# Stick-breaking and retention step on 8 cores: 12 gate units before the tiles and 44 between them

**Trace summary.** The page is one execution under the profiler, slowest core; times in us unless marked ns, Lnnn a source line. Parts: engine busy times, 40 slices in busy tenths (PEclk is TensorE's granted clock), DMA queues, the critical chain, the costliest instruction groups (busy, mean ns, idle before and its releaser), DMA issues.

```text
span 817.7 us, 10609 instructions; the slowest of 8 cores (809.8 to 817.7 us)
## 1 busy us (share of the span) xinstructions
PE 778.4 (95%) x4538; PEld 603.8 (74%) x4538; DVE 455.2 (56%) x450; ACT 350.0 (43%) x334; POOL 22.8 (3%) x53
## 2 busy tenths in 40 slices
PE   1879999999999999989999999999999999999996
PEld 1768988999999996545778778878996554356663
DVE  2846344434796647878547565544111311599986
ACT  5734343244401216667348676656100000166765
POOL 0220000001000000000010000000000000000000
PEclk9999999999999999999999999999999999999998
DMA  8667344535332319999547454446499968999993
GB/s 257 237 184 261 123 155 172 197 127 216 120 149 80 127 53 302 333 346 349 190 166 298 177 204 185 155 165 246 162 333 332 335 205 268 328 307 345 340 344 117
DMA packets 27324, 183.74 MB, mean 225 GB/s; under 512 B 3340, under 2 KB 4108, under 8 KB 5812
## 3 DMA queue, kind: packets, MB, share of 16 engines
q1 hardware_dynamic: 25372, 176.76, 62.0%
q0 software_dynamic: 1184, 4.20, 1.5%
q10 hardware_dynamic: 720, 2.10, 0.7%
HBM read 180.68 MB, written 2.36 MB: 224 GB/s over the span
## 4 chain that ended last, share of the span: by engine, by line
PE 79%; DMA 13%; DVE 3%; ACT 2%; SPq 1%; issue 0%; ACTq 0%; DVEq 0%
PE PS L475 15%; DMA RAW<-w_all 13%; PE PS L632 12%; PE PS L455 8%; PE PS L451 8%; PE PS L452 8%; PE PS L479 7%; PE PS L698 7%; PE PS L647 3%; PE PS L438 3%; DVE LOW L1000 2%; PE PS L507 2%; ACT HIGH L768 2%; PE PS L610 1%; PE PS L653 1%; PE PS L511 1%
## 5 line engine op out<-in xcount | busy, mean ns | idle before, releaser
L1000 DVE TENSOR_TENSOR LOW<-RAW,HIGH 128x2048 fp32r<-128x2048 f32 x121 | 275.6, 2291 | 146.5 <-ACT HIGH L768 145.0
L768 ACT ACTIVATE HIGH<-RAW 128x2048 fp32r<-128x2048 f32 x121 | 230.9, 1916 | 185.7 <-DMA RAW<-w_all 109.4
L475 PE MATMUL PS<-XGH,HIGH 128*128 128x260 f32 x544 | 113.6, 291 | 19.8 <-DVE XGL L1011 19.8
L451 PE MATMUL PS<-HIGH,OWNH 128*72 128x512 f32 x288 | 115.7, 402 | 7.2 <-ACT HIGH L768 7.1
L452 PE MATMUL PS<-HIGH,OWNL 128*72 128x512 f32 x288 | 114.9, 399 | 0.0
L475 PE MATMUL PS<-XGL,HIGH 128*128 128x260 f32 x544 | 111.7, 287 | 0.0
L475 PEld LDWEIGHTS PS<-XGH,HIGH 128*128 128x128 f32 x544 | 86.3, 194 | 21.0 <-ACT HIGH L768 14.1
L475 PEld LDWEIGHTS PS<-XGL,HIGH 128*128 128x128 f32 x544 | 86.1, 194 | 0.0
L455 PE MATMUL PS<-LOW,OWNH 128*72 128x512 f32 x288 | 79.1, 396 | 3.0 <-DVE LOW L1000 3.0
L479 PE MATMUL PS<-XGH,LOW 128*128 128x260 f32 x544 | 68.2, 283 | 0.2 <-DVE LOW L1000 0.2
L479 PEld LDWEIGHTS PS<-XGH,LOW 128*128 128x128 f32 x544 | 66.5, 188 | 0.4 <-DVE LOW L1000 0.4
(11 more groups left out here) (195 smaller groups left out, 789.6 us busy)
## 6 DMA issues: line engine op xcount, KB each, us to landing
RAW<-w_all SPq DMA_DIRECT2D x152, 1024.0 KB, 8.5
XT<-xt SPq DMA_DIRECT2D x4, 1040.0 KB, 15.0
XN<-xn SPq DMA_DIRECT2D x4, 1024.0 KB, 8.9
RAW<-w_own SPq DMA_DIRECT2D x3, 1024.0 KB, 14.6
DEC<-decay_tab ACTq DMA_DIRECT2D x1, 1024.0 KB, 7.1
ST<-state SPq DMA_DIRECT2D x1, 1024.0 KB, 14.0
state_new<-ST SPq DMA_DIRECT2D x1, 1024.0 KB, 8.8
EARLYT<-early_tab ACTq DMA_DIRECT2D x1, 776.0 KB, 13.0
```

Source lines behind the costliest of these rows:

```text
L451: pe.matmul(bank[0:OWN, :], high[:, k0 + j, :], wh[:, cols], start=first and j == 0, stop=False)
L475: pe.matmul(bank, wh[:, k * P:(k + 1) * P], x[:, k, cols], start=k == 0 and x is XGH, stop=False)
L768: act.activation(high_part(n)[:, :], RAW[SLOT[u]][:, :], ACT.Copy).then_inc(S["hi_made"], 1)
L1000: dve.tensor_tensor(LOW[slot][:, :], RAW[slot][:, :], high_part(n)[:, :].bitcast(F32), ALU.subtract)\
```

**Old kernel.**

| | before |
|---|---|
| time, median of 3 runs | 820.48 us (820.44 to 821.76) |
| profiled execution, its own time | 819.48 us |
| its span (slowest core, 7) | 817.7 us, cores 809.8 to 817.7 |
| mean granted TensorE clock of the cores | 0.986 to 0.993 |
| TensorE busy (PE) | 778.4 us, 95% |
| VectorE busy | 455.2 us, 56% |
| ScalarE busy | 350.0 us, 43% |
| mean DMA rate | 225 GB/s, 183.74 MB |
| chain that ended last | PE 79%, DMA 13%, DVE 3%, ACT 2% |
| cut of a unit's high part (line 768, ScalarE) | 121 times, 1916 ns each |
| cut of a unit's low part (line 1000, VectorE) | 121 times, 2291 ns each |

**Computes.**

```python
x_n = rmsnorm(x, norm_gain)                        # 512 prompt rows, 8 samples of 8 rows, width 2048
rq, rk, rv, rg, sq, sk, sv, sg, gr, gs = split(x_n @ w_in)
o_ret = retention(rope(rq), rope(rk) * 128**-0.5, rv)   # 8 heads, decay by distance, state carried on
o_sb  = stick_breaking(sq, sk, sv, bias)           # a[t,s] = beta[t,s] * prod_{s<j<t} (1 - beta[t,j])
ret_branch = groupnorm(o_ret) * ret_gn_gain * silu(rg)
sb_branch  = o_sb * silu(sg)
merged = sigmoid(gr) * (ret_branch @ w_ret_proj) + sigmoid(gs) * (sb_branch @ w_sb_proj)
y = rmsnorm(x + merged @ w_out, final_norm_gain)   # also out: retention states, sb keys and values
```

**Patch.** Twelve gate units run before the tiles and 44 behind them: four behind each of tiles 0 to 4, three behind tiles 5 to 12. The points at which MOV and the first two tiles of x are cut (W_SPLIT, X_SPLIT), the keys' transposition and the loads of x's quarters move to fit. The three extra places XG1 to XG3, which the early gate stage had for its loads, are gone. The first three units of the stick-breaking values go to X0, X1 and X2, that is to x's quarters 0, 1 and 2, as soon as the tiles of that quarter are done; the next four go to 0 to 3 and the eighth to X3. The state's load and the gain's come later in the queue. The arithmetic is the same.

```diff
--- before.py
+++ after.py
@@ -47,12 +47,12 @@
 RING = 4
 PARTS = 3
 
-X_SPLIT = (24, 26)
-W_SPLIT = (10, 14, 18, 22)
+X_SPLIT = (10, 11)
+W_SPLIT = (6, 7, 8, 9)
 
 
 X_BEFORE = (0, 1, 1, 1)
-XN_BEFORE = (None, 3, 9, 15)
+XN_BEFORE = (None, 4, 14, 26)
 N_Q, N_GATE, N_SV, N_RV, N_WSB, N_WRET, N_WOUT = 16, 56, 8, 16, 8, 16, 16
 HEADS = 2 * H
 
@@ -72,7 +72,7 @@
 U_SV = U_GATE + N_GATE
 
 
-UNITS_AFTER = 2 * (3,) + 11 * (2,) + 3 * (0,)
+UNITS_AFTER = 5 * (4,) + 8 * (3,) + 3 * (0,)
 N_EARLY = N_GATE - sum(UNITS_AFTER)
 U_LATE = U_GATE + N_EARLY
 LATE = [[N_EARLY + sum(UNITS_AFTER[:m]) + i for i in range(UNITS_AFTER[m])] for m in range(KT)]
@@ -94,11 +94,11 @@
 
 
 
-(X0, X1, X2, X3, XG0, XG1, XG2, XG3, ZE0, ZZ0, VC0, VC1, OUT0, OUT1, OUT2) = range(RING, RING + 15)
+(X0, X1, X2, X3, XG0, ZE0, ZZ0, VC0, VC1, OUT0, OUT1, OUT2) = range(RING, RING + 12)
 FRONT_HIGH = (VC0, VC1, ZE0)
 BACK_HIGH = (X3, X1, X0, X3, X1, X3, X1, X3, X1)
 GATE_HIGH = (X3, X1, XG0)
-GATE_FIRST = (X0, 3, ZE0, 1, 0, XG1, XG2, XG3, 2, X2)
+GATE_FIRST = (X0, 3, ZE0, 1, 0, 2, X2)
 LAST_ZE0 = U_LATE + sum(UNITS_AFTER[:11])
 
 AHEAD, AHEAD_OF = 2, U_K[13]
@@ -132,13 +132,13 @@
     if u < U_GATE + len(GATE_FIRST):
         return [GATE_FIRST[u - U_GATE]]
     if u < U_LATE:
-        return [1, 2, 0, X2, ZE0, 3]
+        return [3, ZE0, 1, 0, 2, X2]
     if u < LAST_ZE0:
         return [0, 1, ZE0]
-    if u < U_SV + 2:
+    if u < U_SV:
         return [0, 1]
-    if u < U_SV + 4:
-        return [2, 3]
+    if u < U_SV + N_SV:
+        return [(X0, X1, X2, 0, 1, 2, 3, X3)[u - U_SV]]
     return [0, 1, 2, 3, X3, X2] + [XG0] * (u >= U_RV + RING)
 
 
@@ -260,8 +260,8 @@
         ZE = sb("ZE", [P, KEYT, ZW], zz_at + KEYT * ZW)
         assert zz_at + 2 * KEYT * ZW <= mov_at
         place_at = {n: raw_at + n * UNIT for n in range(RING)}
-        place_at |= {X0: xt_at, X1: xt_at + UNIT, X2: xt_at + 2 * UNIT, X3: xt_at + 3 * UNIT, XG0: xg_at, XG1: xg_at + UNIT,
-                     XG2: xg_at + 2 * UNIT, XG3: xg_at + 3 * UNIT, ZZ0: zz_at, ZE0: zz_at + KEYT * ZW, VC0: ap_at,
+        place_at |= {X0: xt_at, X1: xt_at + UNIT, X2: xt_at + 2 * UNIT, X3: xt_at + 3 * UNIT, XG0: xg_at,
+                     ZZ0: zz_at, ZE0: zz_at + KEYT * ZW, VC0: ap_at,
                      VC1: ap_at + UNIT}
         place_at |= {OUT0 + n: ap_at + 11264 + n * UNIT for n in range(PARTS)}
         RAW = {p: sb(f"RAW{p}", [P, UNIT], place_at[p]) for p in sorted(set(SLOT))}
@@ -354,16 +354,17 @@
                     sp.wait_ge(S["xl_made"], 4)
                     sp.wait_ge(S["sq_made"], 4)
                     sp.wait_ge(S["xs_made"], 1)
-                if u >= U_GATE and SLOT[u] == X0:
+                if U_GATE <= u < U_LATE and SLOT[u] == X0:
                     sp.wait_ge(S["z_mm"], H)
                 if U_GATE <= u < U_LATE and SLOT[u] == ZE0:
                     sp.wait_ge(S["suffix"], 5)
-                if U_GATE <= u < U_LATE and SLOT[u] in (0, XG1, XG2, XG3):
+                if U_GATE <= u < U_LATE and SLOT[u] == 0:
                     sp.wait_ge(S["w_used"], U_GATE)
                 if U_GATE <= u < U_LATE and SLOT[u] == X2:
                     sp.wait_ge(S["z_ret"], H)
-                if SLOT[u] in (X3, X2) and u >= U_SV:
-                    sp.wait_ge(S["ax_mm"], KT)
+                if SLOT[u] in (X0, X1, X2, X3) and U_SV <= u < U_RVC:
+
+                    sp.wait_ge(S["ax_mm"], 4 * (1 + (X0, X1, X2, X3).index(SLOT[u])))
                 if SLOT[u] == XG0:
                     sp.wait_ge(S["w_used"], U_RV)
                 if u < U_GATE:
@@ -383,7 +384,7 @@
                     for c in range(4):
                         part = slice(4 * c, 4 * c + 4)
                         sp.dma_start(OWNT[:, part, :], xt_own[:, part, :]).then_inc(S[f"own_in{c}"], 16)
-                if u == U_GATE + 16:
+                if u == U_GATE + 8:
 
                     sp.wait_ge(S["w_used"], U_GATE + 1)
                     sp.dma_start(XN[:, 0:4, :], xn[:, 0:4, :]).then_inc(S["xn_in0"], 16)
@@ -397,10 +398,9 @@
                     sp.dma_start(k_new, KO[:, :, :]).then_inc(S["k_out"], 16)
                     sp.wait_ge(S["k_ev"], HEADS + 1)
                     sp.dma_start(v_head, KTB[HEADS % 2][:, 0:SEQ]).then_inc(S["v_out"], 16)
-                if u == U_SV + RING + 1:
-
-                    sp.wait_ge(S["ax_mm"], KT)
+                if u == U_RVC + 1:
                     sp.dma_start(ST[:, :, :], state).then_inc(S["state_in"], 16)
+                    sp.wait_ge(S["w_used"], U_SV + 2)
                     sp.dma_start(GAINB[0:OWN, :], gn_gain.broadcast_to([OWN, H * DV])).then_inc(S["gn_in"], 16)
                 if u == U_WSB + RING + 1:
                     sp.wait_ge(S["w_used"], U_WSB)
@@ -593,7 +593,7 @@
             for g in range(N_EARLY // 4):
                 for q in range(4):
                     gate_unit(4 * g + q)
-                if g == 1:
+                if g == 0:
 
                     pe.wait_ge(S["arg_made"], 5)
                     pe.wait_ge(S["kc_all"], 1)
@@ -1219,7 +1219,7 @@
                         .then_inc(S["mov_lo"], 1)
                 if n in X_SPLIT:
                     raw_low(X_SPLIT.index(n))
-                if n == 9:
+                if n == 4:
                     dve.wait_ge(S["kc_back"], 1)
                     for c in range(KEYT):
                         dve.tensor_scalar(MOV[:, c, 2 * HQ:MOVW], PS[:, 6, c * P:(c + 1) * P], KDR[:, c:c + 1], None, ALU.mult)
```

**After the run.** New time over old: 1.0482, so slower.

The changed kernel took 860.66 us, median of 5 runs, against 820.91 us for the kernel before: a ratio of 1.0482 with a 95% interval of 1.0468 to 1.0497. It is slower by 40 us, above the forecast range of 822 to 845.

The account below looks back on a forecast made before the run. Transfers were taken to bound the early gate stage and TensorE the tiles. 820.5 less 5.9 saved plus 20 (waits of 18, x's second quarter 2) gave 834.6, say 835 us; range 822 to 845.

Parts of the forecast that it names:

- Which engine bounds where: Early gate stage bound by transfers (DMA busy 0.99), tiles stage by TensorE (busy 178.4 of 179 us).
- The saving ahead of the tiles: 16 units moved from early gate stage to tiles save 16 x (3.14 - 2.77) = 5.9 us, if data is ready.
- The wait for a free place: Late loads delay the fourth unit 1.8 us (five tiles, 9), the third in tiles 11 and 12 4.6 us (9).
- upper price: Between the tiles, with loads landing after 6.1 us, the seven waits come to 26 us instead of 18.
- Earlier loads of the values bring nothing: In the values stage TensorE is busy 35.46 of 36 us, so earlier values bring nothing by themselves.
- the load of x's second quarter: Queued beside the first load that a fourth unit waits for, it may add 2 us.

**Why the direction was right and the size wrong.**

The kernel became slower by 4.8%, 40 us, because TensorE, which had hardly a gap (1.1 us) while it worked on the 16 tiles of x and on the gate units between them (a unit is 1 MB of gate weights), now waits there. Three causes are shown. The main one: three (in the last tiles two) places in SBUF for raw weights are too few for four (three) gate units in a row. With one place more (in the last tiles two more), the kernel took 828.9 us instead of 860.7. The copies of two gate groups out of PSUM come too late in ScalarE's queue: moved ahead, on top of the fourth place, they bring it from 828.9 to 813.9 us. And TensorE's clock falls behind some of the gaps, which is a part of what both cost: with the gaps filled by extra matmuls and the causes of the waits left in place, the time was about 7 us lower. The direction was no luck: the wait that the prediction named is the largest part of the loss. The size was wrong, because that wait was priced too low and the other two causes were not in the sum.

Point by point:

- **Which engine bounds where: right.** The prediction had the early gate units bound by transfers and the tiles by TensorE. With the extra places and the earlier copies the stretch from the first tile to the values took 223.6 or 223.7 us in every core: the 179.2 of before plus 16 units at 2.77 us make 223.5.
- **The saving ahead of the tiles: right in kind, and about right in size.** It was put at 5.9 us, 3.14 less 2.77 us for each of 16 units. The kernel with the extra places and the earlier copies was faster than before by 0.56%, 4.6 us, with an interval of 3.2 to 6.0. The cores differ much: in the profiled executions its tiles began 5.4 us sooner than the 44.3 us of the moved units explain, on the mean of the eight cores, those of the changed kernel 4.2, but only 3.0 from slowest core to slowest core. There TensorE stood still for 3.6 us ahead of its ninth unit. The unit's load was issued at 316.35 us, 2.4 us after that of a quarter of x, and landed 16.4 us later, while the DMA engines were busy 1.00 of the time (316 to 334 us). That the quarter of x made it late is likely, and not tested.
- **The wait for a free place: right, and the main cause.** The prediction said that the fourth unit behind tiles 0 to 4 and the third behind tiles 11 and 12 wait for a load that is issued only when the first unit ends. The trace shows just these waits, and the extra places removed every one of them. Its size is the term of the sum that failed first: 1.8 us for each four-unit tile were forecast, and 2.7 to 4.4 were lost, 18 instead of 9 in all. Behind tiles 0 to 3 the load landed after 5.9 to 6.2 us and not 4.9. The prediction had that figure, 6.1, from a place with three units in a row, and used it only as an upper price. Why the load is slower there stays open: a second load was issued 2.8 us behind it in these places, but also where it landed after 4.8 or 4.9. A gap of 2.4 us behind tile 0 was then followed by a unit of 4.5 us instead of 2.8, at a lower clock.
- **The wait for a PSUM bank: not in the sum, put at nothing without a reason.** Behind tile 7 it forecast no loss and 7.2 us were lost; behind tile 11 it forecast 4.6 and 12.3 were lost. A gate group may start only when the group two before it has left its PSUM bank, and the new spread of units lets groups end with the first unit behind one tile and the bank be asked for by the third unit behind the next. The copy out of the bank was written for ScalarE one step of the tiles later, behind cuts and silus, and in the trace ScalarE did them in that order. Moved one step ahead it brought 15 us (828.9 to 813.9). Ahead of the copy behind tile 7, a cut had waited 4.14 us for one of the two places for high parts (what ScalarE cuts out of a unit for TensorE); whether a third such place would have helped was not tested, but with the copy moved the two were enough.
- **The clock: not in the sum at all.** The loss was counted as idle time only. TensorE was busy 233.6 us in the stage where its work is some 223: the 11 us between them are matmuls at the lower of its two clock levels (0.43 us instead of 0.23, 1.2 GHz instead of 2.4) behind gaps. The Trainium skill's page "TensorE: Matmul & The Clock Gate", section "HAM oscillation — how this bites in real kernels", describes this: a wait for data lets the clock fall, and the next work starts slowly. This case's trace agrees: the granted clock was 0.81 in the stretch of tile 11, where TensorE had stood still for 9.7 us, and 1.00 once the gap was filled.
- **Earlier loads of the values bring nothing: right.** The other places for the values' weights and the later loads of state and gain, alone on the kernel before, gave a ratio of 1.0009 (0.9993 to 1.0025).

Sum of the misses in the slowest core, each with its slow matmuls: the four-unit tiles cost 9 us more than forecast, tile 7 cost 7.2 more, tiles 11 and 12 cost 19.8 instead of 9, and the stage ahead of the tiles won 3 less. That is 30 us, where 26 separate the forecast of 835 from the 860.66 measured. The forecast also held 2 us for the load of x's second quarter, which stand in none of these terms, so 28 of the 30 count against 26, and 2 us are left over. Of those 2 us nothing is seen in the trace: with that load issued 0.4 us behind it, the weights' load behind tile 0 landed after 5.9 us, and those behind tiles 1 to 3, where no quarter was loaded beside them, after 6.1 to 6.2.

**What to carry to other kernels.**

Work moved into a stage where an engine is busy without a gap costs only its own time if its inputs keep up in bursts, not only on average. Count for the unit that waits longest: the end that frees its place, the load, each cut, and the same for its PSUM bank, following all that stands ahead of the copy in the queue of the engine that empties it. The page "Perfetto Trace Analysis" of the Trainium skill, section "Optimization Strategy", says that the same gap coming back on the engine that should be saturated can mean that there isn't enough SBUF or PSUM for the next tile; here SBUF places were too few, and a PSUM bank was emptied late. One extra 1 MB place (two in the last tiles) in regions that were dead at that time, with the copies of two gate groups moved, turned a loss of 40 us into a gain of 4.6. And a gap on TensorE is to be priced with the slow matmuls behind it: here 34.4 us of idle time came with some 11 us of slow work.

**What the runs showed of the hardware that had not been expected.**

Equal gaps did not cost the same. In core 1 of the changed kernel TensorE idled 2.38 and 2.69 us ahead of the fourth unit behind tiles 0 and 1, and 2.56, 2.54 and 1.96 us behind tiles 2 to 4. These are the windows of its five stretches:

```profile
355.00:376.70 21.70, 19.32 (x86) 13.87 (x86) 11.72 (x9) 5.29 (x5) 2.59 (x11) 0.92 0.47 168
376.70:398.40 21.70, 19.01 (x85) 13.67 (x85) 10.47 (x7) 10.94 (x10) 0.00 (x0) 0.92 0.63 220
398.40:419.10 20.70, 17.89 (x87) 12.90 (x86) 11.01 (x8) 11.02 (x12) 0.00 (x0) 1.00 0.58 213
419.10:439.70 20.60, 17.79 (x86) 12.81 (x85) 11.71 (x9) 11.84 (x14) 0.00 (x0) 1.00 0.68 245
439.70:459.70 20.00, 17.80 (x85) 12.80 (x85) 11.71 (x9) 11.85 (x14) 0.00 (x0) 1.00 0.56 210
```

The clock fell behind the first two gaps and not behind the other three, which cost 1 us less each. Behind tile 0 it fell only some 1.0 us after TensorE had begun again: the matmuls from 372.17 to 373.2 still took full speed.

All eight cores of this execution say the same. Behind tiles 7, 11 and 12 TensorE stood still 24 times, for 4.0 to 10.8 us, and the granted clock of the stretch was 0.75 to 0.92 every time. Behind tiles 0 to 4 it stood still 40 times, for 1.1 to 3.2 us, and the clock fell in 11 of the stretches, to 0.92 or 0.93. The length of the gap does not tell which: these are the stretches of tile 3 in core 6, with a gap of 3.20 us, and in core 2, with one of 1.92:

```profile
407.43:428.71 21.28, 17.81 (x85) 12.84 (x85) 11.71 (x9) 11.89 (x14) 0.00 (x0) 1.00 0.65 229
407.08:428.15 21.07, 19.16 (x85) 13.71 (x85) 12.58 (x11) 12.95 (x16) 0.00 (x0) 0.92 0.67 232
```

What decides for the short ones is not settled by these runs.

A load of 1 MB of weights, issued between the ends of tiles 0 and 11 in core 1, landed after 4.8 us at the least, 6.1 at the median and 9.7 at the most. Whether another load was issued 2.8 us behind it does not explain the difference: one was, both behind tile 0 (5.9 us) and behind tile 11 (4.8 us).
